# Own space and banks for the first seven-product tile, and 16 weight block sums per down phase formed in the rounds and kept in HBM

### Which function is being tuned?

```python
def rmsnorm(x, g):
    y = x * lax.rsqrt(jnp.mean(x * x, axis=-1, keepdims=True) + NORM_EPS)
    return y * g
...
def swiglu(x, w_gate, w_up, w_down):
    return (jax.nn.silu(x @ w_gate) * (x @ w_up)) @ w_down
...
x = x + 0.5 * rmsnorm(swiglu(rmsnorm(x, ffn1_pre_norm), ffn1_w_gate, ffn1_w_up, ffn1_w_down), ffn1_post_norm)
x = x + rmsnorm(hybrid_mixer(rmsnorm(x, mix_pre_norm), ...), mix_post_norm)
x = x + 0.5 * rmsnorm(swiglu(rmsnorm(x, ffn2_pre_norm), ffn2_w_gate, ffn2_w_up, ffn2_w_down), ffn2_post_norm)
```

### What was edited?

Passages. The high parts of the first up block and of the first difference of the gate blocks get a place of their own for the first tile. In `f1` the plain results get tiles and banks of their own, and VectorE forms all operands of the first tile ahead of the last two plain results; in `f2` the first product of the first tile goes to bank 4. The planner's dependences for the operands follow.

Down weights. For m = 0 and m = 6, the block sums of steps 3 to 10 are no longer formed in the down phase. In each of the 8 rounds, and for each of the two tiles, two blocks of 256 KB are loaded ahead of the up weights, VectorE adds them, and the sum is stored to HBM; the down phase loads the one sum instead of two blocks. The diff, cut to its core:

```diff
+ROUND_SUMS = (0, DOWN_N - 1)
+ROUND_FIRST = 3
+ROUNDS = FG - ROUND_FIRST
+
+
+def kept_sum(m, k):
+    return m in ROUND_SUMS and k >= ROUND_FIRST
+
+
+def summed(m, k):
+    return len(DOWN_W[m]) > 1 and not kept_sum(m, k)
...
+        kept_raw = at("kept_weights", 160, [P, 4, P])
+        kept_two = at("kept_weights_two", 162, [P, 4, P])
...
+        kept = nc.dram_tensor("kept_weight_sums", (len(ROUND_SUMS) * ROUNDS, P, 4, P), F32).ap()
...
+            def kept_in(i, s):
+                wait(sp, p + "_kept_out", 16 * (2 * (i - 2) + s))
+                for n, (out, rows) in enumerate(DOWN_W[ROUND_SUMS[s]][:2]):
+                    w = a["d" + p[1]][FG * rows + ROUND_FIRST:FG * (rows + 1)]
+                    sp.dma_start((kept_two if n else kept_raw)[:], tile_of(w, i - 2)[:, 4 * out:4 * out + 4])\
+                      .then_inc(sem(p + "_kept_in"), 16)
+
+            def kept_store(i, s):
+                wait(sp, p + "_kept_sum", 2 * (i - 2) + s + 1)
+                sp.dma_start(tile_of(kept[ROUNDS * s:ROUNDS * s + ROUNDS], i - 2), kept_raw[:]).then_inc(sem(p + "_kept_out"), 16)
+
             def rounds(first, last):
                 with sp.Fori(first, last) as i:
                     g_next(i, 0)
+                    kept_in(i, 0)
                     v_next(i, 0, 0)
                     store(i - 1, 1)
                     v_next(i, 0, 1)
+                    kept_store(i, 0)
                     g_next(i, 1)
+                    kept_in(i, 1)
                     v_next(i, 1, 0)
                     store(i, 0)
                     v_next(i, 1, 1)
+                    kept_store(i, 1)
+            wait(sp, p + "_act_out", 16 * 2)
...
+        def first_bank(p, first):
+            return 4 if first and p == "f2" else 0
...
-                if sums:
+                if first:
                     wait(pe, p + "_s_dve", n)
...
+            def plain_read(n):
+                if first:
+                    wait(pe, p + "_up", n)
...
-            up, second, third, gate = (banks(b) for b in range(4))
+            up, second, third, gate = (banks(b) for b in (first_bank(p, first), 1, 2, 3))
 
             ready(1)
             read(3 - 11)
-            product_pe(pe, up, b_hi[:, 0], v_lo[:, 0], part(nh, 0, 1), part(nl, 0, 1)).then_inc(sem(p + "_seven"), 1)
+            if first and p == "f2":
+                pe.wait_ge(sem("rstd_rb"), RSTD["t2_pre1"])
+            else:
+                plain_read(2)
+            product_pe(pe, up, first_hi[:, 0] if first else b_hi[:, 0], v_lo[:, 0], part(nh, 0, 1), part(nl, 0, 1)).then_inc(sem(p + "_seven"), 1)
             ready(2)
-            formed(17 if p == "f2" else 19)
+            formed(17)
             read(7 - 11)
-            product_pe(pe, third, t3_hi, t_lo[:, 3], part(nh, 0, 0), part(nl, 0, 0)).then_inc(sem(p + "_seven"), 1)
+            plain_read(2)
+            product_pe(pe, third, first_hi[:, 1] if first else t3_hi, t_lo[:, 3], part(nh, 0, 0), part(nl, 0, 0)).then_inc(sem(p + "_seven"), 1)
             ready(3)
-            formed(18 if p == "f2" else 19)
+            formed(18)
             read(1 - 11)
+            plain_read(2 if p == "f1" else 4)
             product_pe(pe, second, t_hi[:, 1], t_lo[:, 1], lambda k: s2_hi[:, k, :], lambda k: s2_lo[:, k, :])\
...
-                wait(pe, p + "_up", 1)
+                pe.wait_ge(sem("rstd_rb"), RSTD[t + "_pre"])
...
                     for k in range(KT):
-                        mm = pair(m, 1, m, k, 1)
+                        mm = pair(6 + m, 1, m, k, 1)
...
-                plain(2)
+                for n in range(2):
+                    operand_hi(n)
                 for k in range(KH):
                     difference_hi(k)
                 act.wait_ge(sem("rope_step"), ROPE_STEPS + 16 * 2)
                 for n in range(2):
                     s4_copy(n)
-                plain(3)
+                for n in range(2, 7):
+                    operand_hi(n)
...
-                act.copy(b_hi[:, n], v_raw[:, n]).then_inc(sem(p + "_t_hi"), 1)
+                to = first_hi[:, 0] if is_first(i, s) and n == 0 else b_hi[:, n]
+                act.copy(to, v_raw[:, n]).then_inc(sem(p + "_t_hi"), 1)
...
+                if is_first(i, s) and p == "f1":
+                    plain(2)
+                    plain(3)
...
-                if n == 0:
+                if n == 0 and t == "t2":
+                    act.wait_ge(sem("half_x"), past_half("t2", 1, KT) + KT)
+                elif n == 2:
                     wait(act, p + "_gu_mm", 4)
...
-                b = (0, 2, 4, 0)[u]
+                b = 2 * u
+                gate, silu, up = plain_tiles[t]
...
+                wait(v, p + "_s_dve", 9)
                 plain(0, s4_sum)
                 plain(1, lambda n: s4_sum(2 + n))
                 for n in range(4):
                     operand_sum(n)
-                s2_low()
-                s1_low()
-                plain(2)
+                operand_low(0)
+                operand_low(1)
                 for k in range(KH):
                     difference_low(k)
-                plain(3, lambda n: None if n else operand_low(0))
+                operand_low(2)
+                s2_low()
+                operand_low(3)
+                operand_low(4)
+                s1_low()
+                operand_low(5)
+                s4_low(0)
+                operand_low(6)
+                s4_low(1)
+                plain(2)
+                plain(3)
...
+            def kept_add(i, s):
+                wait(v, p + "_kept_in", 32 * (2 * (i - 2) + s + 1))
+                v.tensor_tensor(kept_raw[:], kept_raw[:], kept_two[:], DOWN_W[ROUND_SUMS[s]][2])\
+                 .then_inc(sem(p + "_kept_sum"), 1)
+
+            def tile(i, s, more, keep=False):
...
+                if keep:
+                    kept_add(i, s)
...
             with v.Fori(2, LAST_PAIR) as i:
-                tile(i, 0, True)
-                tile(i, 1, True)
+                tile(i, 0, True, True)
+                tile(i, 1, True, True)
...
-                        if len(DOWN_W[m]) > 1:
+                        if summed(m, k):
                             add("DVE", "w_sum", ("dw_sum", m, k), 0.61, w)
...
+            if kept_sum(m, k):
+                sp.dma_start(dw_raw[p][j][:], kept[ROUNDS * ROUND_SUMS.index(m) + k - ROUND_FIRST])\
+                  .then_inc(sem(f"{p}_dn_w_in{j}"), 16)
+                return
...
+            wait(sp, p + "_kept_out", 16 * 2 * ROUNDS)
...
-                add("ACT", "t_hi", ("operand_hi", n), 0.63, ("seven_in",), ("round", 3, KT - 1),
+                add("ACT", "t_hi", ("operand_hi", n), 0.63, ("seven_in",),
+                    ("round", 3, KT - 1) if n > 1 else ("resid", "t2", 1, KT - 1),
```

More of the change, by code:

```diff
@@ L81, in down_slot_of @@
     return (FG * m + k) % len(DOWN_SLOTS[p])
+ROUND_SUMS = (0, DOWN_N - 1)
[5 more added lines that the diff above has]
+    return len(DOWN_W[m]) > 1 and not kept_sum(m, k)
 def w_loads(p, m, k):
     n = down_slot_of(p, m, k)
-    return sum(min(len(DOWN_W[a]), 2) for a in range(m + 1) for b in range(FG)
+    return sum(2 if summed(a, b) else 1 for a in range(m + 1) for b in range(FG)
                if (a, b) <= (m, k) and down_slot_of(p, a, b) == n)
-W_SUMS = FG * sum(len(u) > 1 for u in DOWN_W)
+W_SUMS = sum(summed(a, b) for a in range(DOWN_N) for b in range(FG))
 B_SUMS = FG * sum(len(u) > 1 for u in DOWN_B)
@@ L99 @@
               "dn_sum": len(SUMS), "dn_w_in9": 0, "dn_w_in10": 0}
+KEPT = {"dn_w_in0": ("kept_in", 16 * 4 * ROUNDS), "dn_w_sum": ("kept_sum", 2 * ROUNDS),
+        "dn_b_second0": ("kept_out", 16 * 2 * ROUNDS)}
 for _n in range(9):
@@ L106 @@
           "dn_b_second0": ("rope_sin", 2), "dn_w_in9": ("sd_x_mm", CH), "dn_w_in10": ("sd_cb_mm", CH)}
+KEPT_OF = {kept: (new, count) for new, (kept, count) in KEPT.items()}
+for _n, (_, _count) in KEPT.items():
+    FFN_COUNTS[_n] += _count
 JOINT = {n: f"{old}_{new}" for new, (old, _) in SHARED.items() for n in (old, "ff_" + new)}
@@ L115, in sem @@
             if name[:3] in ("f1_", "f2_"):
-                name = "ff_" + name[3:]
+                name = "ff_" + KEPT_OF.get(name[3:], (name[3:],))[0]
             name = JOINT.get(name, name)
@@ L129, in wait, with offset @@
             if not isinstance(value, int) or value > 0:
-                eng.wait_ge(sem(name), value + (FFN_COUNTS[name[3:]] if name[:3] == "f2_" else 0)
-                            + (SHARED[name[3:]][1] if name[3:] in SHARED and name[0] == "f" else 0))
+                eng.wait_ge(sem(name), value + offset(name))
+        def offset(name):
+            p, rest = name[:3], name[3:]
+            if p not in ("f1_", "f2_"):
+                return 0
+            after = KEPT[rest][1] if rest in KEPT else 0
+            rest = KEPT_OF.get(rest, (rest,))[0]
+            return after + (FFN_COUNTS[rest] if p == "f2_" else 0) + (SHARED[rest][1] if rest in SHARED else 0)
         nh = at("norm_hi", 0, [P, KT, S], FR)
@@ L158, in build @@
```

(55 more changed lines are left out.)

### Where does the old version spend its time?

How to read it: one execution, slowest core, us unless ns; L and a number is a source line. 1 busy time by engine, 2 the same in 40 slices (tenths; PEclk the granted TensorE clock), 3 DMA queues, 4 the chain that set the end, 5 groups by cost and what they waited for, 6 DMA issues and landing times. The chain is left out here.

```text
span 2233.4 us, 29464 instructions
## 1 busy us (share of the span) xinstructions
PE 2175.1 (97%) x10148; PEld 1778.8 (80%) x10148; DVE 1748.0 (78%) x2707; ACT 1012.1 (45%) x1837; POOL 229.5 (10%) x213
## 2 busy tenths in 40 slices
PE   9999999999998999999999999999999999999998
PEld 7788887878877877778788777788888888887887
DVE  8777777799898787786666676878877777779988
ACT  6323332255553576787632684323522322335454
POOL 0000000000000344444200233300000000000000
PEclk9999999999999999999999999999999999999999
DMA  4222234385453001001131124223132224247644
GB/s 145 66 85 85 85 119 154 95 310 176 164 192 102 29 10 38 31 18 58 42 102 48 64 107 172 83 79 120 66 95 85 83 83 170 83 154 269 224 139 160
DMA packets 101608, 245.00 MB, mean 110 GB/s; under 512 B 10752, under 2 KB 12800, under 8 KB 99968
## 3 DMA queue, kind: packets, MB, share of 16 engines
q1 hardware_dynamic: 101504, 243.65, 32.5%
HBM read 199.24 MB, written 44.37 MB: 109 GB/s over the span
## 5 line engine op out<-in xcount | busy, mean ns | idle before, releaser
L1399 PE MATMUL psum<-f_down_b_hi,f_down_w_hi 128*128 128x512 f32 x616 | 241.2, 392 | 6.2 <-DVE f_down_w_lo L1388 3.8
L1400 PE MATMUL psum<-f_down_b_lo,f_down_w_hi 128*128 128x512 f32 x616 | 240.4, 390 | 0.0
L1401 PE MATMUL psum<-f_down_b_hi,f_down_w_lo 128*128 128x512 f32 x616 | 240.4, 390 | 0.0
L690 ACT CAST plain_hi<-up_raw 128x512 fp32r<-128x512 f32 x80 | 49.5, 619 | 244.6 <-DMA up_raw<-in_gu 238.5
L716 ACT ACTIVATE sum<-sum 128x512 f32<-128x512 f32 x80 | 50.6, 633 | 212.0 <-DVE sum L1001 128.5
L1399 PEld LDWEIGHTS psum<-f_down_b_hi,f_down_w_hi 128*128 128x128 f32 x616 | 116.0, 188 | 33.7 <-DVE f_down_w_lo L1388 5.9
L694 ACT CAST t_hi<-t_raw 128x512 fp32r<-128x512 f32 x160 | 97.2, 620 | 87.2 <-DVE t_raw L890 81.6
L1401 PEld LDWEIGHTS psum<-f_down_b_hi,f_down_w_lo 128*128 128x128 f32 x616 | 116.0, 188 | 24.5
L1400 PEld LDWEIGHTS psum<-f_down_b_lo,f_down_w_hi 128*128 128x128 f32 x616 | 115.9, 188 | 23.9
L467 PE MATMUL psum<-norm_hi,plain_hi 128*128 128x512 f32 x320 | 125.5, 392 | 7.8 <-DVE up_lo L895 5.2
L2208 PE MATMUL psum<-norm_hi,tile_hi 128*128 128x512 f32 x320 | 129.1, 403 | 1.8 <-DVE z_scaled L2630 1.8
(11 more groups left out here) (398 smaller groups left out, 5768.8 us busy)
## 6 DMA issues: line engine op xcount, KB each, us to landing
f_down_w_raw<-in_d SPq DMA_DIRECT2D x154, 256.0 KB, 2.8
f_down_w_two<-in_d SPq DMA_DIRECT2D x110, 256.0 KB, 3.8
act_scratch<-act_stage_f SPq DMA_DIRECT2D x44, 512.0 KB, 5.4
gate_raw<-in_gu SPq DMA_DIRECT2D x40, 512.0 KB, 4.4
up_raw<-in_gu SPq DMA_DIRECT2D x80, 256.0 KB, 4.4
raw_tile<-in_w_att SPq DMA_DIRECT2D x28, 512.0 KB, 3.5
act_first_rows<-act_scratch SPq DMA_DIRECT2D x4, 2048.0 KB, 11.1
act_second_rows<-act_scratch SPq DMA_DIRECT2D x8, 1024.0 KB, 8.7
```

Of the source, the lines that this page charges most:

```text
L1399: pe.matmul(o, dw_hi[p][j][:, d, :], db_hi[p][j][:], start=(k == 0), stop=False)
L1400: pe.matmul(o, dw_hi[p][j][:, d, :], db_lo[p][j][:], start=False, stop=False)
L1401: return pe.matmul(o, dw_lo[p][j][:, d, :], db_hi[p][j][:], start=False, stop=(k == FG - 1))
```

### How long did it take before?

| | before |
|---|---|
| time, median of 3 runs | 2229.76 us |
| the profiled execution's own time | 2235.22 us |
| span of the profiled execution | 2233.4 us |
| TensorE (PE) busy | 2175.1 us, 97% |
| VectorE (DVE) busy | 1748.0 us, 78% |
| ScalarE (ACT) busy | 1012.1 us, 45% |
| DMA queue q1, share of 16 engines | 32.5%, 243.65 MB |
| gate load of 512 KB, issue to landing, median | 4.4 us |
| up load of 256 KB, issue to landing, median | 4.4 us |
| granted clock of TensorE, 60 to 65 and 65 to 70 us | 0.75 and 0.57 of full speed |

### What happened to the run time?

Change in run time: +1.3%.

The changed kernel took 2261.71 us (median of 4, 2256.0 to 2263.57), beside 2232.28 us for the kernel before on the same chip: 1.0131 times as long (95% interval 1.011 to 1.0152). That is slower by 29.4 us, where 17 were forecast, and outside the forecast range. The two profiled executions lie only 20.8 us apart in span (2233.4 and 2254.2): the one of before took 2.9 us more than its median, and the one of the changed kernel, the shortest of its four, 5.7 us less. About 5 us of this is TensorE's clock: from 1549 to 1590 us the granted clock was 0.83 before, and 0.96 in the same stretch of work of the changed kernel (1560 to 1601 us).

The account below looks back on a forecast made before the run. The prediction took TensorE, busy 97% of the span, to bound the kernel. From 2229.8 us it took 8.5 of gains and added 26 lost in the rounds: 2247 us, 8 times in 10 between 2233 and 2258.

Parts of the forecast that it names:

- this chain: In a steady round, VectorE's sums wait for the up load and precede the gate bank's add, which TensorE's next product follows.
- the slack of 0.3 us: In a steady round, the gate bank's add ends at 160.02 and TensorE's next product starts at 160.31.
- a delay of 1.7 us or more: In each round, the add that frees the gate bank comes 1.7 us later or more.
- The rival: In the rounds, new loads overlap the up load, pace holds, only gains remain: 2222 us; faster by over 0.3%: 0.10.
- 1.4 to 2.0 us are lost per round, 22 to 32 us in 16: Loss in the 16 rounds (8 per phase): the add's delay less the slack; entered as 26 us.
- that pass in one tile only, at 0.6 us: One more VectorE pass, some 0.6 us, in the unbroken VectorE chain before the gate issue of a round.
- two issues of 0.57 us and 512 KB: In each round, two issues (1.1 us at the spacing of 0.57) and 512 KB are put ahead of the up load.
- 8 to 9 us: Total gain from the first passage, the second passage and the down starts.
- 4 in the first passage: Gain of 4 us in the first passage, where the first product starts without the 5.2 us wait.
- 2 in the second: Gain of 2 us at the second passage, which holds a wait of 2.6 us.
- the 3 that it expected to come back: First passage: VectorE's plain results come behind the operands, so about 3 us returns at the third and fourth accumulations.
- 2 to 3 us, at the down starts only: Gain of 2 to 3 us at the down starts by one fewer VectorE pass per step.

### Why the direction was right and the size too small

**The main cause.** The 29.4 us are lost in the rounds of both SwiGLU blocks, and most of them are due to the order of the loads: with the two kept loads issued right behind the up load instead of right ahead of it, and nothing else changed, the kernel took 2235.2 us instead of 2261.7, and the rounds 632.6 us instead of 655.6. The other 19 us over the 613.7 of before stay in the rounds even so: about 7 in the first tiles of round 8, 8 in the other first tiles and 4 in the second ones. The kept sums in the better order still cost more than they bring, for without them (the passages' half alone) the kernel took 2225.95 us. VectorE's extra pass is the second cause: with the pass alone left out the kernel took 2249.8 us, 11.9 less. In the first tile of each round VectorE waits for the up weights before it can get to the add that frees TensorE's gate bank. They landed 12.7 us into the tile and now land 14.7 us into it; the slack was about 0.3 us; TensorE waited 31.1 us in 16 such places, where it had waited 3.1 us in 3.

**Where the forecast was right.** It named this chain (up load, VectorE's sums, the gate bank's add, TensorE's next product), the slack of 0.3 us, and a delay of 1.7 us or more. The first tiles grew by 1.9 us (median, 19.05 to 20.96), within the forecast 1.4 to 2.0 us per round. The rival, that the new loads overlap the up load and it lands nearly as before (2222 us), didn't happen.

**Where it failed.** The term "1.4 to 2.0 us are lost per round, 22 to 32 us in 16", entered as 26, should have been 42: rounds 2 to 9 of both blocks took 613.7 us before and 655.6 after. The forecast took the same loss for all 16 rounds and only in one tile of each. In the 14 rounds other than round 8 the first tiles grew by 27.6 us, where 26 for 16 rounds leaves 23 for them; about 2 us of this is a slower clock in one tile. The rest are three things that it left out.

- Round 8, which the sum counted like the others. Its first tile went from 21.0 and 20.5 us to 25.7 and 26.0, 10.2 us in the two blocks. The gate and up loads issued in it stand behind three loads of activation rows, 5.5 MB together, which already kept TensorE waiting before the change. In the changed kernel these row loads start 2.6 us ahead of the tile instead of 6.2: SP issues them behind the store of the kept sum, and that store waits for VectorE. The last of them lands 3.0 and 3.4 us later into the tile, and the up load right behind it 3.2 and 4.0 us later (18.0 and 18.2 us instead of 14.8 and 14.2). The rest of the growth is about the clock, 0.93 of full speed over these tiles where it was 1.00 before, an estimated 1.8 us each (0.07 of 26 us). Why the row loads land late is not settled. With VectorE's pass left out, the kept store no longer held them, and they started 4.5 and 4.1 us ahead of the tile; the up load still landed 17.9 and 17.5 us into it. So the hold alone is not the cause, and the rest may be the slower landing of the activation store and the kept loads in the same queue, which no run separates.

  With the kept store moved behind the row loads, these went out 3.9 us ahead of the tile, but the store now landed 16.0 us after its issue, the next kept load waited for it, and the tiles took 28.6 and 29.0 us. The tile also stays long with the kept loads cut to 16 KB (25.4 us, clock 0.87), behind the up load (24.2, clock 0.93) and without VectorE's pass (26.4, clock 0.87); it is short only without kept sums at all (20.6 and 19.4).
- The second tile of each round: 19.3 us instead of 19.0, about 4 us in 16, gone without VectorE's extra pass. The forecast counted that pass in one tile only, at 0.6 us, and there it delayed the issues by 0.33.
- TensorE's clock after some of the waits. This is part of the sizes above, not added to them. In round 8 of the changed kernel, after an idle time of 4.77 us, matmuls of the same shape followed each other at 0.43 us instead of 0.23 until about 369 us:

```profile
366.28 0.79 PE L514 MATMUL psum<-s_hi_a,plain_hi 128*128 128x512 f32 x1 [4.77 <-DVE sum L1077]
366.87 0.63 PE L515 MATMUL psum<-s_lo,plain_hi 128*128 128x512 f32 x1
367.30 0.63 PE L516 MATMUL psum<-s_hi_a,gate_lo 128*128 128x512 f32 x1
...
369.01 0.60 PE L514 MATMUL psum<-s_hi_b,plain_hi 128*128 128x512 f32 x1
```

The granted clock was 0.67 of full speed from 320 to 325 us, in round 7 and after a wait of 1.83 us, and 0.66 from 366 to 371 us. Each is a stretch at 1.2 GHz and the rest at 2.4 (busy time of each engine in each stretch, with the clock, the DMA share and GB/s at the end):

```profile
320.00:325.00 5.00, 3.83 (x10) 3.01 (x11) 4.83 (x9) 1.77 (x3) 0.00 (x0) 0.67 0.14 52
366.00:371.00 5.00, 4.72 (x14) 3.79 (x15) 4.73 (x9) 1.95 (x4) 0.00 (x0) 0.66 0.14 52
371.00:400.00 29.00, 28.90 (x127) 23.59 (x127) 21.02 (x33) 7.96 (x14) 0.00 (x0) 1.00 0.31 92
```

The tile of round 8 grew by 4.7 us although its wait grew by 3.1 (1.69 before, 4.77 after); that of round 7 took 22.9 us, about 2 more than its neighbours. Before the change the granted clock was 1.00 in all rounds. Other waits of 1.8 to 2.0 us were not followed by a slower clock, so which ones are stays open.

**The two parts of the delay.** The forecast put two issues of 0.57 us and 512 KB ahead of the up load and didn't say which counts. With the loads cut to 16 KB each at the same places, the up weights landed 13.5 us into the tile, 0.8 us late instead of 2.0, and the kernel took 2238.7 us: the bytes are 1.2 us of it. The other 0.8 us go with an issue 1.44 us later. The Trainium skill, DMA: Bandwidth & Descriptors, "Queues, rings and completion order", says that each DMA engine consumes the descriptors of one sequencer's queue in ring order, and the trace agrees: the load behind 512 KB comes 1.2 us later than the one behind 32 KB, while 512 KB issued behind the up load made its time from issue to landing only 0.5 us longer (5.2 instead of 4.7). The Trainium skill, DMA: Bandwidth & Descriptors, "Where 436 GB/s comes from", gives 435 GB/s for the SBUF ports and about 358 GB/s for transfers between HBM and SBUF; by these, 480 KB less take an estimated 1.1 to 1.4 us less, and the 1.2 us measured lie between.

**The gains.** Forecast 8 to 9 us, of which 4 in the first passage and 2 in the second. The 4 doesn't follow from the forecast's own rows: a wait of 5.2 us less the 3 that it expected to come back is 2.2. In the traces the first passage gained 3.3 us in all (the start of round 2 moved from 105.4 to 102.1), although 2.5 us came back as a wait for a VectorE add, close to the 3 that the forecast had estimated. The second gained about 2: the stretch of some 105 us ahead of its round 2 became 7.1 us shorter, of which about 5 are the slower clock there in the execution of before. With the passages' half alone the kernel took 2225.95 us, 4.8 less than before, with an interval of the ratio (0.9966 to 1.0005) that doesn't exclude no change. The kept sums' gain was put at 2 to 3 us, at the down starts only; between the traces with and without them it is 4.8 us from the start of the first down phase to the attention scores, and 3.1 us from the start of the second to the end. The forecast missed the far end of the first down phase: there VectorE's eight passes fewer took away 5.2 us of waits for the first norm results (`norm_lo`), and left one of 3.3 us in which TensorE waited for nothing that the profile shows.

**The sum again.** 2229.8 + 42 - 5 (passages) - 8 (kept sums in the down phases) gives 2259 us; 2261.7 was measured, beside 2232.3 for the kernel before in the same comparison.

### What carries over to other kernels?

Work that moves into a loop where the bottleneck engine seems never to wait has to be held against the smallest slack of that loop, for each load by name; here 0.3 us of slack against a load that came 2.0 us late, 16 times. In one queue the place of a load counts as well as its size: with the same two loads per tile, the same adds and the same stores, the rounds were 42 us longer with the loads ahead of the one that was needed next, and 19 us longer with them behind it, both more than the 8 us that the sums gave back in the down phases. And price the iteration that is already late by itself: round 8 lost about 5 us in each block where the others lost about 2. A store that waits for a result also holds every load issued behind it on the same engine: the row loads went out right behind the kept store, 1.5 to 3.4 us after what they needed had landed.

### What did the runs show of the hardware that was not expected?

A store of 256 KB issued behind 5.5 MB of loads took 16.0 us from issue to landing, against 2.2 us ahead of them. A later load that reused its tile had to wait, and everything behind that load on the issuing engine waited with it: the kernel took 2263.9 us. The Trainium skill, DMA: Bandwidth & Descriptors, "Anatomy of one DMA — SWDGE (gpsimd) path", says that DMA engines do not wait on semaphores and that the wait happens on the sequencer that issues; the trace agrees, with SP's next issue 6.0 us after the gate load instead of 0.7.

A load issued 1.44 us later landed only 0.8 us later when almost no bytes were added ahead of it (the kept loads cut to 16 KB). A likely reason is that part of its time had been spent behind the 512 KB gate load; no run varies that load.
